# The wide multiply of the last attention's probabilities moved from VectorE to GpSimd

## The chip, the cores and the metric

One core of a Trainium2 chip runs the whole program. The metric is the device time in microseconds of one execution, as the median of several runs. All arithmetic is in f32.

## The reference, cut to what matters

The program is two blocks of layers one after the other on 256 tokens of width 1024: a first block with two mixers and two expert layers, and a second block with a recurrent layer and a sparse attention layer. The change touches only the attention of that last layer (`nsa_layer`). Per head it computes softmax probabilities of three branches and of a memory attention, and weighs them:

```python
sc = jnp.where(dist >= 0, sc - slope_b * dist, NEG_INF)
p = jax.nn.softmax(sc, axis=-1)
o = jnp.einsum('bgrqk,bgqkd->bgrqd', p, vg)
...
gates = jax.nn.sigmoid(gate_logits).reshape(b, s, g, r, 3)
o = gates[..., 0:1] * o_cmp + gates[..., 1:2] * o_slc + gates[..., 2:3] * o_win
...
y = jnp.concatenate([o * jax.nn.silu(z), ym * jax.nn.silu(zm)], axis=-1)
return x + (y @ w_out)
```

There are 16 heads of 64 channels, and 4 memory heads of 64 channels with 256 memory tokens. The sum behind it is a product with `w_out` and a last normalisation.

## The kernel before, in words

Each engine has its own order of instructions, written out by hand, and semaphores join them (`wait_ge` and `then_inc` through the class `Signal`). A stage ends when TensorE, VectorE and ScalarE have met (`Stage`); GpSimd and the loading queue don't take part in that meeting.

The last attention is `pair_attention`, called from `nsa_layer`. Its work is cut into 20 units, each for 128 queries and a pair of heads. The lower head of a pair uses the lower 64 rows of TensorE, the upper one the others. Units 0 to 7 are for the first 128 queries, with 128 keys; units 8 to 15 are for the second 128 queries, with 256 keys. Each has two parts a head (the two branches that use the full keys), so a unit holds 4 segments of probabilities: 4 x 128 = 512 or 4 x 256 = 1024 elements in each of 128 partitions. Units 16 to 19 are the memory heads, with one part a head and 256 keys: 2 x 256 = 512 elements, and no gates. The compressed branch is worked out for all units ahead of the loop (`cs`, `cT`).

What each engine does for a unit u (L numbers are those of the profile):

- TensorE, scores (L3189): two products into two banks, three units ahead of the rest.
- VectorE, `bias_and_low` (L3258): for each segment it adds the distances to the scores, writes the sum to `pair_probs` and keeps the smallest. The source is in PSUM, the biases in SBUF.
- ScalarE, `exps` (L3323): the exponential of each segment with its sum, two units ahead.
- VectorE, `normalize`: the reciprocal of the sums (L3267), times the gates where there are any (L3269), both 128 x 4 or 128 x 2 elements, and then the wide multiply of all segments by these weights, in place (L3273).
- TensorE (L3223): transposes of the segments in blocks of 128 x 128 against the identity, 4 in a small unit, 8 in a large one, 4 in a memory unit. The blocks of the lower head go to bank 4, those of the upper one to bank 5.
- ScalarE copies bank 4 (L3334) and VectorE bank 5 (L3306) to `probsT` (the trace names it hT, the tensor whose room it uses).
- TensorE: the product of the compressed branch (L3236) and the products with the values (L3242).
- VectorE, gating (L3313): the output in PSUM times the silu gate, into `nsa_yT`.

The order of the loop, by engine, in its pass u:

- TensorE waits until unit u is normalised and both copies of unit u-1 are done, transposes unit u, forms the products of unit u-1, and then the scores of unit u+3.
- VectorE copies bank 5 of unit u, normalises unit u+1, gates unit u-1, and does bias and low of unit u+3.
- ScalarE copies bank 4 of unit u and takes the exponentials of unit u+2.

`pair_probs` has four buffers, `probsT` two, and the scores two pairs of banks. GpSimd has no instruction in this stage. In front of the loop VectorE normalises unit 0 and then copies the transposed compressed probabilities (L3301), for which TensorE's first transposes wait. Behind the stage comes the product with `w_out` (`out_stage`, L872) and the final normalisation.

The two lines that matter most:

```python
step(nc.vector.reciprocal(w, sums))
nc.vector.tensor_tensor(d, d, wide.unsqueeze(2).to_broadcast([P, 2 * m, keys]), ALU.mult).then_inc(normal.up(), 1)
```

`step` lets VectorE wait for its own instruction before it goes on.

Of the kernel before, what the change touches and what calls it, by code (L numbers as in the profile page):

```python
# [20 lines left out]
ALU = mybir.AluOpType  # L21
# [3 lines left out]
P = 128  # L25
# [167 lines left out]
def program(nc, A, consts, dists, out, last_stage=None):  # L193
    with ExitStack() as ctx, ExitStack() as end:
# [102 lines left out]
        for layer in range(2):  # L297
            if layer == 0:
# [3 lines left out]
                w = A["even_w_in"][0]  # L302
# [38 lines left out]
        w = A["nsa_w_in_2"][0]  # L341
# [60 lines left out]
        def signal(name):  # L402

            s = signals.setdefault(name, None) or Signal(sem(name))
            signals[name] = s
            s.start = s.n
            return s
# [9 lines left out]
        gates = [memory_kv, sb(st_first, "gates1", [P, 2, D])]  # L417
# [2739 lines left out]
        def pair_attention(units, zeros, qT, cmp_kT, cmp_v, cmp_bias, gates):  # L3157

            n, AHEAD = len(units), 3
            with ExitStack() as st:  # L3160
# [9 lines left out]
                summed, done = signal("att_out_ready"), signal("att_tile_done")  # L3170
                c_scored, c_low, c_exp = signal("index_dots_ready"), signal("route_max_ready"), signal("route_exp_ready")
                c_norm, c_turned, c_in = signal("route_weighed"), signal("tiles_turned"), signal("cmp_hidT_ready")

                def segments(u):
                    return [(par, part) for par in range(2) for part in range(units[u]["parts"])]
# [8 lines left out]
                with Stage(whole, met) as block:  # L3184
# [65 lines left out]
                    def _(dve):  # L3250
                        def step(ins):
                            ins.then_inc(vector_steps.up(), 1)
                            dve.wait_ge(vector_steps.sem, vector_steps.n)
# [6 lines left out]
                            ins.then_inc(shifted.up(), 1)  # L3260

                        def normalize(u):
                            m, keys = units[u]["parts"], units[u]["keys"]
                            dve.wait_ge(exped.sem, exped.at(u + 1))
                            sums = total[:, u % 4, :].rearrange("p (h b) -> p h b", h=2)[:, :, 0:m]
                            w = weight[:, u % 4, :].rearrange("p (h b) -> p h b", h=2)[:, :, 0:m]
                            step(nc.vector.reciprocal(w, sums))  # L3267
                            if units[u]["gates"] is not None:
                                step(nc.vector.tensor_tensor(w, w, units[u]["gates"], ALU.mult))  # L3269
                            d = probs[:, u % 4, :, :] if m == 2 else probs[:, u % 4, 0::2, :]  # L3270
                            d = d[:, :, 0:keys]
                            wide = weight[:, u % 4, :] if m == 2 else weight[:, u % 4, 0::2]
                            nc.vector.tensor_tensor(d, d, wide.unsqueeze(2).to_broadcast([P, 2 * m, keys]), ALU.mult).then_inc(normal.up(), 1)  # L3273

                        nc.vector.memset(zeros[:, :], 0.0).then_inc(vector_steps.up(), 1)
                        dve.wait_ge(vector_steps.sem, vector_steps.n)
# [25 lines left out]
                        for u in range(n + 1):  # L3302
                            if u < n:
                                dve.wait_ge(turned.sem, turned.at(2 * u + 2))
                                blocks = units[u]["parts"] * (units[u]["keys"] // P)
                                nc.vector.tensor_copy(probsT[:, u % 2, 4:4 + blocks, :].rearrange("p i q -> p (i q)"), bank[5][:, 0:blocks * P]).then_inc(odd_in.up(), 1)  # L3306
                            if u + 1 < n:
                                normalize(u + 1)
                            if u >= 1:
                                w = u - 1  # L3310
                                dve.wait_ge(summed.sem, summed.at(w + 1))
                                dst, gate = units[w]["out"]
                                nc.vector.tensor_tensor(dst, bank[6 + w % 2][:, 0:P], gate, ALU.mult).then_inc(done.up(), 1)  # L3313
                            if u + AHEAD < n:
                                bias_and_low(u + AHEAD)

                    @block.scalar
                    def _(act):
# [159 lines left out]
```

## Time and profile before

| | |
|---|---|
| time, median of 3 runs | 2025.0 us (2023.58 to 2028.53) |
| time of the profiled execution | 2029.76 us |
| its span | 2027.9 us |
| mean granted TensorE clock | 0.915 of full speed |
| instructions | 26640 |
| busy: TensorE, VectorE, ScalarE, GpSimd | 1701.1, 607.0, 361.7, 73.9 us |
| HBM traffic | 571.41 MB read, 13.11 MB written |

The profile is of one execution. Its span is the time between the first and the last instruction; the time of the execution has 1.9 us more around it. PE is TensorE's matmul, PEld its weight load, DVE VectorE, ACT ScalarE, POOL GpSimd. Instructions of one engine are pipelined: a row's duration reaches from its start to its end, and the next can start before that end, so the way through an engine is best read from start to start. Windows and timelines give their times in us from the span's start. A release by several semaphores is put down to the last of them. The last attention's loop lies at 1924 to 1984 us.

### The profile page before, as it was taken

To read this page: it belongs to the slowest core of one execution; us is meant where nothing else is said; L and a number is where in the kernel's file an instruction comes from. 1 tells how busy PE (TensorE), PEld (TensorE's weight loads), DVE (VectorE), ACT (ScalarE), POOL (GpSimd) and SP (SyncE) were. 2 spreads that over 40 slices of the span, in tenths; PEclk is the share of its full clock that TensorE was granted. 3 is DMA by queue.
4 is the path that set the end of the run, shared out by engine and by line. 5 is a ranking of instruction groups with operands and counts; after the bars stand their busy time and mean duration, and the time that the engine had idled before them with its cause. 6 is when DMAs were issued, how large, how long until landed. Compare 5 with 4: busy or idle time off the path is not lost.

```text
span 2027.9 us, 26640 instructions
## 1 busy us (share of the span) xinstructions
PE 1701.1 (84%) x11324; PEld 1062.7 (52%) x11324; DVE 607.0 (30%) x1546; ACT 361.7 (18%) x817; POOL 73.9 (4%) x80
## 2 busy tenths in 40 slices
PE   6998779966767667899988877787699998999988
PEld 4756764533333334655545433353378884568753
DVE  2657643211111112571321111111142052311292
ACT  1113113100000001221410100000121132211271
POOL 0000100000000000000000000000100000000000
PEclk9997998989788889899898888888899999999899
DMA  9995326999999999664599999999984343056100
GB/s 353 377 301 208 84 84 249 395 428 429 427 429 428 428 428 408 220 247 189 193 426 423 428 427 430 423 428 428 424 297 165 125 171 114 1 176 210 53 1 32
DMA packets 142767, 582.35 MB, mean 287 GB/s; under 512 B 30940, under 2 KB 42332, under 8 KB 117984
## 3 DMA queue, kind: packets, MB, share of 16 engines
q1 hardware_dynamic: 113504, 558.49, 68.7%
q10 hardware_dynamic: 24000, 10.32, 2.0%
q0 software_dynamic: 5184, 12.43, 1.8%
q8 instruction: 57, 0.93, 0.2%
q14 instruction: 22, 0.18, 0.0%
HBM read 571.41 MB, written 13.11 MB: 288 GB/s over the span
## 4 chain that ended last, share of the span: by engine, by line
PE 50%; DMA 35%; DVE 7%; issue 2%; ACT 2%; PEld 1%; PEldq 1%; SPq 0%; DVEq 0%; ACTq 0%
DMA ring<-in_exp_w_dram 34%; PE bank L735 14%; PE bank L724 6%; PE bank L872 6%; PE bank L2133 5%; PE bank L2497 3%; PE bank L2487 2%; PE bank L2194 2%; PE bank L2139 1%; DMA ring<-in_ada_w_dram 1%; PE bank L1999 1%; DVE pair_probs L3273 1%; DVE pair_probs L3258 1%; PE bank L2004 1%; PEldq L167 1%
## 5 line engine op out<-in xcount | busy, mean ns | idle before, releaser
L2133 PE MATMUL bank<-ring,hidden_room 128*32 128x512 f32 x2032 | 291.6, 698 | 174.1 <-DMA ring<-in_exp_w_dram 172.0
L735 PE MATMUL bank<-hT,ring 128*128 128x256 f32 x1344 | 292.7, 380 | 2.6 <-ACTq L167 2.2
L735 PEld LDWEIGHTS bank<-hT,ring 128*128 128x128 f32 x1344 | 255.7, 191 | 38.5 <-issue 3.8
L2133 PEld LDWEIGHTS bank<-ring,hidden_room 128*32 128x32 f32 x2032 | 64.8, 120 | 326.2 <-DMA ring<-in_exp_w_dram 187.6
L2394 DVE COPY hidden_room<-bank 128x512 f32<-128x512 f32 x64 | 44.2, 691 | 517.8 <-PE bank L2133 517.8
L2194 PE MATMUL bank<-ring,hidden_room 128*32 128x256 f32 x1984 | 160.3, 478 | 45.9 <-DMA ring<-in_exp_w_dram 31.4
L2139 PEld LDWEIGHTS bank<-kc,hidden_room 128*128 128x128 f32 x1024 | 135.5, 206 | 72.7 <-issue 65.3
L2139 PE MATMUL bank<-kc,hidden_room 128*128 128x32 f32 x1024 | 142.8, 285 | 3.0 <-DVE hidden_room L2394 1.6
L2194 PEld LDWEIGHTS bank<-ring,hidden_room 128*32 128x32 f32 x1984 | 74.5, 130 | 99.6 <-issue 67.2
L2301 ACT COPY hidden_room<-bank 128x512 f32<-128x512 f32 x64 | 37.4, 585 | 476.5 <-PE bank L2133 476.5
L724 PE MATMUL bank<-ring,hT 128*128 128x512 f32 (+2 forms) x288 | 116.0, 564 | 0.0
L2105 POOL DMA_INDIRECT expert_out<-hidden_room,route_spots x60 | 58.5, 975 | 1156.3 <-DVE hidden_room L2407 1142.7
L724 PEld LDWEIGHTS bank<-ring,hT 128*128 128x128 f32 x288 | 55.4, 193 | 58.2 <-issue 54.1
L1896 PE MATMUL bank<-xn_kept,member 128*32 128x256 f32 x1024 | 70.9, 394 | 1.3 <-DVE member L1889 1.3
L2407 DVE TENSOR_TENSOR hidden_room<-bank,gate_quarters 128x256 f32<-128x256 f32 x64 | 27.2, 424 | 144.6 <-PE bank L2194 144.6
L1896 PEld LDWEIGHTS bank<-xn_kept,member 128*32 128x32 f32 x1024 | 37.2, 117 | 57.5 <-issue 46.4
L2305 ACT ACTIVATE hidden_room<-bank 128x128 f32<-128x128 f32 x64 | 17.7, 277 | 263.2 <-PE bank L2139 263.2
L872 PE MATMUL bank<-ring,hT 128*128 128x512 f32 x128 | 55.8, 594 | 2.9 <-DVEq L167 2.9
L436 PE MATMUL bank<-kc 128*128 128x256 f32 x218 | 56.5, 411 | 0.0
L2497 PE MATMUL bank<-ring,hT 128*128 128x512 f32 x128 | 56.3, 594 | 0.0
L436 PEld LDWEIGHTS bank<-kc 128*128 128x128 f32 x218 | 43.1, 205 | 13.1 <-issue 7.3
L2397 DVE TENSOR_TENSOR hidden_room<-bank,hidden_room 128x128 f32<-128x128 f32 x64 | 18.6, 291 | 102.9 <-PE bank L2139 102.9
(588 smaller groups left out, 1873.9 us busy)
## 6 DMA issues: line engine op xcount, KB each, us to landing
ring<-in_exp_w_dram SPq DMA_DIRECT2D x189, 2048.0 KB, 26.9
ring<-in_ada_w_dram SPq DMA_DIRECT2D x24, 2048.0 KB, 17.0
ring<-in_hawk_w_in_dram SPq DMA_DIRECT2D x15, 2048.0 KB, 9.2
ring<-in_even_w_in_dram SPq DMA_DIRECT2D x7, 2048.0 KB, 19.5
ring<-in_gla_w_in_dram SPq DMA_DIRECT2D x6, 2048.0 KB, 19.4
ring<-in_nsa_w_in_dram SPq DMA_DIRECT2D x5, 2048.0 KB, 7.9
ring<-in_even_w_out_dram SPq DMA_DIRECT2D x2, 2048.0 KB, 8.3
expert_out<-kc POOLq DMA_DIRECT2D x8, 512.0 KB, 9.2
```

What stands on the lines that cost most here:

```text
L436: nc.tensor.matmul(dst[:, 0:C_EARLY - 1], ident, kc[:, 0:C_EARLY - 1], start=True, stop=True)
L724: last = nc.tensor.matmul(pair[t][:, 0:n], src[:, k, t * P:(t + 1) * P], w[:, k, :], start=(k == 0), stop=(k == KD - 1))
L735: last = nc.tensor.matmul(pair[m // 2][0:rows, (m % 2) * T:(m % 2 + 1) * T], w[:, k, m * P:m * P + rows], src[:, k, :], start=(k == 0), st ...
L872: last = nc.tensor.matmul(bank[2 * half + t][:, :], src[:, k0 + k, t * P:(t + 1) * P], slot(c)[:, k, :], start=(k0 + k == 0), stop=(k0 + k ...
L1896: last = nc.tensor.matmul(dst[quarters[h], 0:QC], member[:, q, t, :], xn[:, t, h * QC:(h + 1) * QC], start=(t == 0), stop=(t == TT - 1))
L2105: pool.indirect_dma_start(spots, bass.IndirectOffsetOnAxis(ap=spot[:, e:e + 1], axis=0), own_y[:, e % 2, :], None, bounds_check=NQ * EXPER ...
L2133: last = nc.tensor.matmul(dst[quarters[k % NQ], :], own[:, q, k % 2, k // 2, :], w[:, k, :], start=(k < NQ), stop=(k >= KD - NQ))
L2139: last = nc.tensor.matmul(dst[:, f * CAP:(f + 1) * CAP], rows[:, f * P:(f + 1) * P], fold, start=True, stop=True)
L2194: last = nc.tensor.matmul(bank[5 + q][quarters[h], 0:QC], own_hidT[:, q, f, :], w2[:, f, h * QC:(h + 1) * QC], start=(f == 0), stop=(f == ...
L2394: nc.vector.tensor_copy(own_side.rearrange("p (f s) -> p f s", f=FT), bank[3][:, :].rearrange("p (s f) -> p f s", f=FT)).then_inc(side_cop ...
L2487: last = nc.tensor.matmul(dst, w[:, k, m * P:m * P + rows], hT[:, k, :], start=(k == 0), stop=(k == KD - 1))
L2497: last = nc.tensor.matmul(bank[i % 4][:, :], hT[:, k, t * P:(t + 1) * P], slot(c)[:, k, :], start=(k == 0), stop=(k == KD - 1))
```

## The change

VectorE makes the weights only and signals each unit's with a new signal (it takes up a semaphore that other stages use under the name `norm_inverse_ready`). For a unit with gates the signal is given by the multiply with the gates, for a memory unit by the reciprocal. The wide multiply, the same 20 in the same shapes and in place, goes to GpSimd, in a block of its own: for each unit it waits for the signal and gives the signal that the transposes wait for. Everything else, the order of the other engines included, stays.

```diff
--- before.py
+++ after.py
@@ -3170,6 +3170,7 @@
                 summed, done = signal("att_out_ready"), signal("att_tile_done")
                 c_scored, c_low, c_exp = signal("index_dots_ready"), signal("route_max_ready"), signal("route_exp_ready")
                 c_norm, c_turned, c_in = signal("route_weighed"), signal("tiles_turned"), signal("cmp_hidT_ready")
+                weighed = signal("norm_inverse_ready")
 
                 def segments(u):
                     return [(par, part) for par in range(2) for part in range(units[u]["parts"])]
@@ -3260,17 +3261,15 @@
                             ins.then_inc(shifted.up(), 1)
 
                         def normalize(u):
-                            m, keys = units[u]["parts"], units[u]["keys"]
+                            m = units[u]["parts"]
                             dve.wait_ge(exped.sem, exped.at(u + 1))
                             sums = total[:, u % 4, :].rearrange("p (h b) -> p h b", h=2)[:, :, 0:m]
                             w = weight[:, u % 4, :].rearrange("p (h b) -> p h b", h=2)[:, :, 0:m]
-                            step(nc.vector.reciprocal(w, sums))
-                            if units[u]["gates"] is not None:
-                                step(nc.vector.tensor_tensor(w, w, units[u]["gates"], ALU.mult))
-                            d = probs[:, u % 4, :, :] if m == 2 else probs[:, u % 4, 0::2, :]
-                            d = d[:, :, 0:keys]
-                            wide = weight[:, u % 4, :] if m == 2 else weight[:, u % 4, 0::2]
-                            nc.vector.tensor_tensor(d, d, wide.unsqueeze(2).to_broadcast([P, 2 * m, keys]), ALU.mult).then_inc(normal.up(), 1)
+                            if units[u]["gates"] is None:
+                                nc.vector.reciprocal(w, sums).then_inc(weighed.up(), 1)
+                            else:
+                                step(nc.vector.reciprocal(w, sums))
+                                nc.vector.tensor_tensor(w, w, units[u]["gates"], ALU.mult).then_inc(weighed.up(), 1)
 
                         nc.vector.memset(zeros[:, :], 0.0).then_inc(vector_steps.up(), 1)
                         dve.wait_ge(vector_steps.sem, vector_steps.n)
@@ -3314,6 +3313,16 @@
                             if u + AHEAD < n:
                                 bias_and_low(u + AHEAD)
 
+                    @block.gpsimd
+                    def _(pool):
+                        for u in range(n):
+                            m, keys = units[u]["parts"], units[u]["keys"]
+                            d = probs[:, u % 4, :, :] if m == 2 else probs[:, u % 4, 0::2, :]
+                            d = d[:, :, 0:keys]
+                            wide = weight[:, u % 4, :] if m == 2 else weight[:, u % 4, 0::2]
+                            pool.wait_ge(weighed.sem, weighed.at(u + 1))
+                            nc.gpsimd.tensor_tensor(d, d, wide.unsqueeze(2).to_broadcast([P, 2 * m, keys]), ALU.mult).then_inc(normal.up(), 1)
+
                     @block.scalar
                     def _(act):
                         def exps(u):
```

## Rows read from the trace of the kernel before

**Rows 1.** The page, part 1: busy time, share of the span and instructions of each engine.

```profile
PE 1701.1 (84%) x11324; PEld 1062.7 (52%) x11324; DVE 607.0 (30%) x1546; ACT 361.7 (18%) x817; POOL 73.9 (4%) x80
```

**Rows 2.** Windows: length, busy us and instructions by engine, PEclk, DMA share, GB/s.

```profile
1924.05:1984.30 60.25, 51.01 (x442) 34.39 (x441) 54.48 (x215) 39.58 (x148) 0.00 (x0) 0.98 0.00 1
...
1926.00:1929.00 3.00, 2.11 (x18) 1.42 (x18) 2.48 (x14) 2.50 (x11) 0.00 (x0) 1.00 0.00 0
...
1944.00:1947.00 3.00, 2.08 (x16) 1.14 (x13) 2.93 (x12) 2.22 (x9) 0.00 (x0) 1.00 0.00 0
...
1977.00:1980.00 3.00, 2.16 (x22) 1.33 (x20) 2.11 (x9) 1.66 (x6) 0.00 (x0) 1.00 0.00 0
...
1983.00:1986.00 3.00, 2.35 (x12) 1.36 (x9) 0.58 (x2) 0.00 (x0) 0.00 (x0) 0.50 0.17 31
```

**Rows 3.** Waits, 1915 to 1985 us: engine, line and releaser, us, times, longest.

```profile
PEld bank L3223 <- DVE pair_probs L3273: 18.2, 18, 1.8
```

**Rows 4.** Groups by line and form, VectorE, 1924 to 1985 us.

```profile
L3273 DVE TENSOR_TENSOR pair_probs<-pair_probs,pair_stat 128x1024 f32<-128x1024 f32 x8 | 9.8, 1224 | 0.3
...
L3273 DVE TENSOR_TENSOR pair_probs<-pair_probs,pair_stat 128x512 f32<-128x512 f32 x12 | 8.3, 691 | 0.4
```

**Rows 5.** Timeline, units of 128 keys: start, us, engine, line, operands, count [idle].

```profile
1925.79 0.63 PE L3223 MATMUL bank<-kc,pair_probs 128*128 128x128 f32 x4 [0.87 <-DVE gates L3301]
...
1926.45 0.42 DVE L3306 COPY hT<-bank 128x256 f32<-128x256 f32 x1 [0.81 <-PE bank L3223]
...
1927.19 0.69 DVE L3273 TENSOR_TENSOR pair_probs<-pair_probs,pair_stat 128x512 f32<-128x512 f32 x1
...
1927.94 0.66 PE L3223 MATMUL bank<-kc,pair_probs 128*128 128x128 f32 x4 [0.89 <-DVE pair_probs L3273]
...
1938.18 0.42 DVE L3306 COPY hT<-bank 128x256 f32<-128x256 f32 x1
```

**Rows 6.** Timeline, where the scores of 256 keys begin.

```profile
1937.28 0.65 PE L3223 MATMUL bank<-kc,pair_probs 128*128 128x128 f32 x4 [0.29 <-DVE pair_probs L3273]
...
1939.85 0.42 DVE L3258 CUSTOM_DVE_ANT_0 pair_probs<-bank,nsa_bias 128x256 f32<-128x256 f32 x1
...
1941.23 0.42 DVE L3306 COPY hT<-bank 128x256 f32<-128x256 f32 x1
```

**Rows 7.** Timeline, units of 256 keys.

```profile
1947.60 0.68 DVE L3306 COPY hT<-bank 128x512 f32<-128x512 f32 x1
...
1948.60 1.22 DVE L3273 TENSOR_TENSOR pair_probs<-pair_probs,pair_stat 128x1024 f32<-128x1024 f32 x1
...
1961.03 1.09 PE L3223 MATMUL bank<-kc,pair_probs 128*128 128x128 f32 x8 [0.32 <-DVE pair_probs L3273]
...
1963.30 1.13 PE L3189 MATMUL bank<-nsa_kT,nsa_qT 64*128 64x512 f32 x4
...
1970.60 1.22 DVE L3273 TENSOR_TENSOR pair_probs<-pair_probs,pair_stat 128x1024 f32<-128x1024 f32 x1
...
1971.88 1.09 PE L3223 MATMUL bank<-kc,pair_probs 128*128 128x128 f32 x8 [0.45 <-DVE pair_probs L3273]
...
1973.01 0.69 DVE L3306 COPY hT<-bank 128x512 f32<-128x512 f32 x1 [0.30 <-PE bank L3223]
```

**Rows 8.** Timeline, the last four units (memory heads, no gates).

```profile
1978.06 0.42 DVE L3306 COPY hT<-bank 128x256 f32<-128x256 f32 x1
...
1979.34 0.66 PE L3223 MATMUL bank<-kc,pair_probs 128*128 128x128 f32 x4 [0.84 <-DVE pair_probs L3273]
...
1980.03 0.42 DVE L3306 COPY hT<-bank 128x256 f32<-128x256 f32 x1 [0.55 <-PE bank L3223]
...
1980.56 0.69 DVE L3273 TENSOR_TENSOR pair_probs<-pair_probs,pair_stat 128x512 f32<-128x512 f32 x1
...
1982.06 0.42 DVE L3306 COPY hT<-bank 128x256 f32<-128x256 f32 x1 [0.61 <-PE bank L3223]
```

**Rows 9.** Groups by line and form, GpSimd, whole span.

```profile
L3465 POOL MEMSET const-float32-1.0<- 128x1 f32 x1 | 0.1, 105 | 0.0
```

## The prediction

> **What bounds the kernel now.** I read the page first: TensorE is busy 84% of the span, VectorE 30%, GpSimd 4% [rows 1]. Over the whole program that says little about this change, which touches only the last attention. So the second view is the busy time by windows. From the first wide multiply to the end of the stage, 60.25 us, VectorE is busy 54.48, TensorE 51.01, ScalarE 39.58 and GpSimd nothing, at a granted clock of 0.98 [rows 2]. VectorE is the fullest engine there, and this is what speaks for the change. The third view is the waits: 18 of TensorE's 20 groups of transposes were released by the wide multiply of L3273, 18.2 us in sum [rows 3]. That multiply is both a load on VectorE and a link of a loop that passes through TensorE: transposes of unit u, VectorE's copy of them (L3306), weights and wide multiply of unit u+1, transposes of u+1. The question is which of the two matters, so the fourth view is the timeline, read from the start of one copy to the start of the next.
>
> Two kinds of place appear. In units 0 to 5 the copies stand (1938.18 - 1926.45)/5 = 2.35 us apart [rows 5], in the large units (1973.01 - 1947.60)/7 = 3.63 us [rows 7], and these copies carry no idle time: VectorE runs behind its own order. The loop alone would be shorter. For a small unit: copy to wide multiply 1927.19 - 1926.45 = 0.74, wide multiply to transposes 1927.94 - 1927.19 = 0.75, transposes to copy 1926.45 - 1925.79 = 0.66 [rows 5]: 2.15. For a large one 1.00 + 1.28 + 1.13 = 3.41 [rows 7]. So the loop has 0.20 and 0.22 us of slack behind VectorE's order. What that order holds after the wide multiply, gating (L3313) and biases (L3258), is 2.35 - 0.74 - 0.69 = 0.92 and 3.63 - 1.00 - 1.22 = 1.41 us. The last four units are the other kind: from 1978.06 on the loop itself is the period, 1.97 us [rows 8].
>
> **The change, part by part.** (a) VectorE loses 20 wide multiplies, 12 of 0.691 and 8 of 1.224 us, 18.1 us in all [rows 4]. That is no gain by itself, since it pays only down to whatever comes next. (b) The weights stay where they were, behind the copy of unit u in VectorE's order; only the wait after the last of them goes, a few hundredths. Whatever GpSimd takes is therefore in the loop, with nothing beside it that TensorE could turn into an earlier transpose. (c) GpSimd's multiply. No GpSimd arithmetic is in the trace; its nearest row is a one-element memset of 0.105 us [rows 9], a fixed cost no larger than VectorE's. From the two forms of L3273, VectorE streams at (1224 - 691)/512 = 1.04 ns an element and has 0.16 us fixed [rows 4]. Lower bound: VectorE's own 0.69 and 1.22. Upper bound: the two inputs and the output go one after another, three passes, 0.16 + 3 x 0.53 = 1.76 and 0.16 + 3 x 1.07 = 3.36. I take two passes, the inputs in turn and the output beside them, the middle of the bounds as no row is nearer: 1.23 and 2.29. The Trainium skill (GPSIMD Engine Reference, section "Performance versus the Vector engine") speaks against the change: two-input work takes GpSimd 1.96 times VectorE's time (4497 against 2293 ns at 2048 elements). As an estimate by that page's ratio the multiplies would be 1.35 and 2.40, and the sum below 2.3 us higher. No row here shows it. (d) One hand-over more: VectorE to TensorE costs 0.75 - 0.69 = 0.06 [rows 5]; VectorE to GpSimd to TensorE is two. Between 0.06 more and 0.2 more; I take 0.10, because the memset's 0.105 says that starting GpSimd isn't free [rows 9]. From the start of the wide multiply to the transposes that makes 1.23 + 0.16 = 1.39 where it was 0.75, and 2.29 + 0.16 = 2.45 where it was 1.28.
>
> (e) The first multiply has cover. It starts at 1924.05 and TensorE's first transposes at 1925.79, held by another copy [rows 2, 5]: 1.74 us for 1.39. Without that cover it would cost its excess; a one-off start cost of GpSimd would show here. (f) No DMA and no other queue is moved; GpSimd's queue is empty in this stage [rows 2], and behind its waits stand only its own later multiplies. (g) VectorE's waiting grows: it now idles at the copy until the transposes are done. Behind the weights stand gating and biases, 0.92 or 1.41 us, and they have the time of GpSimd and the transposes, 1.39 + 0.66 or 2.45 + 1.13, if the scores are there in time (the relief rival works this out). ScalarE, 39.58 us busy for 20 units, works a unit ahead and stays covered.
>
> The sum goes by intervals between copies. 0 to 5: 0.74 + 1.39 + 0.66 = 2.79 for 2.35, five times, +2.2. 5 to 6: TensorE gives the scores late (transposes at 1937.28, bias at 1939.85, next copy 1941.23 [rows 6]); from their end, 1937.93, to the next copy it is 3.30, TensorE's doing, and replaces 3.05, +0.2. 6 to 8: 2.79 + (0.74 + 2.45 + 1.13) = 7.11 for 1947.60 - 1941.23 = 6.37 [rows 6, 7], +0.7. 8 to 15: seven times 1.00 + 2.45 + 1.13 = 4.58, so 32.1, for 1973.01 - 1947.60 = 25.4 [rows 7], +6.7: here lies most of it. 15 to 17: without the gates the copy-to-multiply way is 0.80, then 0.53; 0.80 + 1.39 + 0.67 and 0.53 + 1.39 + 0.67 make 5.45 for 5.05 [rows 7, 8], +0.4. 17 to 19: 2 x 2.59 for 4.00 [rows 8], +1.2. In all +11.4 us. Against the profiled execution (span 2027.9, time 2029.8) that is a span of 2039.3 and a time of 2041.2. The median shown is 2025.0, 4.8 below that execution; the sum is added to the median: 2036.4.
>
> **Rivals.**
> Relief (the other side: no slower, the sign of a gain). If GpSimd is about as fast as VectorE, the loop stays near 3.41 us and VectorE's order is 1.2 us shorter. What then decides is TensorE's order, with scores last: transposes begin at 1961.03, scores at 1963.30 and take 1.13 [rows 7], so they are done 1963.30 + 1.13 - 1962.12 = 2.31 us after the transposes' end; four biases follow, 1.38 us (1939.85 to 1941.23 [rows 6]). That is 3.69 for a large unit, against 3.63 now. So even then there is almost nothing to win, some tenths in the small units: 0 to -2 us, 2023 to 2025. It decides from the point where the multiply of 1024 elements with its hand-overs takes under 3.69 - 2.13 = 1.56 us. For it speaks VectorE's idle-free stretch and that VectorE's price is one of the two bounds; against it, that it needs GpSimd right at that bound.
> Three passes: each small loop +0.53, each large one +1.07 more, about 14 us in all: 2050.
> Clock. The stage now runs at the full level, 2.4 GHz, with TensorE busy 2.08 to 2.11 us of 3 in places; in the last units it was busy 2.16 of 3, and the granted clock was then 0.50, the 1.2 GHz level, at 1983 to 1986 [rows 2]. In the longer loop the same work is spread over 60.25 + 11.4 us, a share of 71% for 85%, like the stretch before that fall. If a quarter of the stage fell, TensorE's 51.0 us would grow by at most 12.8, of which some 9 in the loop: 2045. Against it: the stretches with 2.08 and 2.11 kept 1.00.
> Contention. VectorE's gating and biases would run while GpSimd multiplies. If they had to wait for it, the period would be 0.74 + 1.39 + 0.92 = 3.05 for 2.79 and 1.00 + 2.45 + 1.41 = 4.86 for 4.58, +0.3 in some 14 units, 4 us: 2040. The Trainium skill (SBUF — State Buffer, section "Who interferes with whom") would have GpSimd and VectorE exclude each other only for instructions of VectorE with two SBUF inputs or in a two-port mode; by that rule only L3269 could collide, and the order keeps it from doing so, and the 4 us would be nothing.
> That the change doesn't do what it says can hardly be: every transpose waits for the signal that only GpSimd now gives.
>
> **How the numbers follow.** Forecast 0.58; three passes 0.06, clock 0.15, contention 0.07, relief 0.14 (nearly all of it within the bound, the rest a gain). About 0.3%, 6 us, is what a measurement of this kernel can tell from no change. A little of the forecast's own spread (multiplies a third cheaper make +4) falls inside it too. So slower 0.84, same 0.14, faster 0.02. The lower end takes in multiplies of about 0.95 and 1.75 us, +4, 2029; the upper end takes in the clock and most of the way to three passes, 2048. Left out below is most of relief (0.13), above about 0.06.
>
> **What would show it.** Right: GpSimd 20 multiplies of about 1.2 and 2.3 us; TensorE's transposes released by GpSimd; copies 4.6 us apart in the large units and 2.8 in the small ones, with VectorE idle before them; VectorE's busy time in the stage down by 18 us. The loop is wrong if the copies stay 3.7 us apart while GpSimd's multiply takes over 1.6 us, for then it is not in the path. The price is wrong if the multiplies differ. Clock: PEclk below 0.9 between 1930 and 1990 us. Contention: VectorE's biases start when GpSimd ends, or last longer than 0.42 us. A start cost: the first multiply several times as long as the second.

## The result, and the profile after

The changed kernel takes 2031.8 us against 2027.4 for the kernel before on the same chip: a ratio of 1.0026 with an interval of 1.0015 to 1.0038, so 3.0 to 7.7 us longer. A second comparison gave 1.0030 (1.0019 to 1.0042). It is a small loss, about half of the +11.4 us that was forecast, and the time is inside the forecast's range of 2029 to 2048.

Whole executions scatter by several us, as work ahead of this stage does; at full clock the stage itself repeats to some hundredths. So from here on the measure is the loop: from TensorE's first transposes (L3223 before, L3224 after) to its first output product (L872). In the profile shown of before that is 1984.58 - 1925.79 = 58.79 us, with a stretch of lower clock at its end; in a second profile of before without that stretch it is 58.05. After it is 63.88, in a second profile 63.91. The difference of the loops at full clock, 63.88 - 58.05 = 5.8 us, is the change. For the loop of before at full clock there is this one profile.

The page of after, part 1 (for [rows 1]), and the loop as a window (for the first of [rows 2]):

```profile
PE 1687.8 (83%) x11324; PEld 1053.0 (52%) x11324; DVE 592.4 (29%) x1526; ACT 360.8 (18%) x817; POOL 101.5 (5%) x100
```

```profile
1926.05:1989.93 63.88, 49.53 (x436) 33.13 (x436) 39.37 (x194) 38.46 (x148) 26.57 (x19) 1.00 0.00 1
```

VectorE has the relief that the change aims at, 39.37 us busy in these 63.88, where it had 54.48 of 60.25 with the first multiply counted in [rows 2], and GpSimd is busy 26.57. No engine is full any more: TensorE does the same 49.5 us of work in 63.88. A stage in which every engine idles is bound by what they wait for from each other, and the waits say by what (us, times, longest):

```profile
PEld bank L3224 <- POOL pair_probs L3324: 25.4, 20, 2.0
...
PE bank L3224 <- POOL pair_probs L3324: 13.6, 16, 1.3
...
DVE hT L3305 <- PE bank L3224: 11.2, 16, 1.6
...
DVE pair_probs L3259 <- PE bank L3190: 8.3, 16, 0.8
```

For the one wait of [rows 3] there are three kinds now. TensorE waits for GpSimd (all 20 groups of transposes), VectorE waits for the transposes (16 times, 11.2 us), and VectorE waits for the scores (8.3 us). The first two are the loop. VectorE no longer runs without a pause; that the third wait doesn't bind is seen in the timeline below. The groups of GpSimd's multiply, against [rows 4]:

```profile
L3324 POOL TENSOR_TENSOR pair_probs<-pair_probs,pair_stat 128x1024 f32<-128x1024 f32 x8 | 15.1, 1892 | 17.2 <-DVE pair_stat L3272 17.2
...
L3324 POOL TENSOR_TENSOR pair_probs<-pair_probs,pair_stat 128x512 f32<-128x512 f32 x12 | 12.5, 1039 | 482.9 <-DVE pair_stat L3272 476.7 <-DVE pair_stat L3269 6.2
```

1.89 and 1.04 us where VectorE took 1.22 and 0.69. And a large unit in the timeline, against [rows 7]:

```profile
1961.66 0.69 DVE L3305 COPY hT<-bank 128x512 f32<-128x512 f32 x1 [0.35 <-PE bank L3224]
...
1962.71 1.89 POOL L3324 TENSOR_TENSOR pair_probs<-pair_probs,pair_stat 128x1024 f32<-128x1024 f32 x1 [2.23 <-DVE pair_stat L3272]
...
1962.80 1.13 PE L3190 MATMUL bank<-nsa_kT,nsa_qT 64*128 64x512 f32 x4
...
1963.97 0.42 DVE L3259 CUSTOM_DVE_ANT_0 pair_probs<-bank,nsa_bias 128x256 f32<-128x256 f32 x1 [0.77 <-PE bank L3190]
...
1964.66 1.09 PE L3224 MATMUL bank<-kc,pair_probs 128*128 128x128 f32 x8 [0.73 <-POOL pair_probs L3324]
...
1965.79 0.69 DVE L3305 COPY hT<-bank 128x512 f32<-128x512 f32 x1 [0.34 <-PE bank L3224]
```

From copy to copy it is 1965.79 - 1961.66 = 4.13 us: copy to GpSimd's start 1.05, GpSimd's start to the transposes 1.95, transposes to the copy 1.13. The four biases (L3259) start at 1963.97 and stand 0.34 to 0.36 us apart, so the last ends at 1965.43, before the next copy, and they don't bind. Of the 1.95 us, 1.89 are the multiply and 0.06 the hand-over.

### The profile page after: what moved, and what is told of

It is laid out like the page before. It is cut to its first block, busy times and chain, and to the rows that moved or that the text cites. A ratio compares the mean times of both kernels' runs of the same rounds, so it can differ in the third digit from the quotient of the medians.

```text
span 2032.3 us, 26642 instructions
## 1 busy us (share of the span) xinstructions
PE 1687.8 (83%) x11324; PEld 1053.0 (52%) x11324; DVE 592.4 (29%) x1526; ACT 360.8 (18%) x817; POOL 101.5 (5%) x100
## 4 chain that ended last, share of the span: by engine, by line
PE 51%; DMA 34%; DVE 6%; issue 3%; ACT 2%; POOL 1%; PEld 1%; PEldq 1%; DVEq 0%; ACTq 0%; SPq 0%; POOLq 0%
DMA ring<-in_exp_w_dram 31%; PE bank L735 14%; PE bank L724 6%; PE bank L872 6%; PE bank L2133 5%; PE bank L2497 3%; PE bank L2194 2%; PE bank L2487 2%; PE bank L2139 1%; DMA ring<-in_hawk_w_mem_kv_dram 1%; POOL pair_probs L3324 1%; DMA ring<-in_ada_w_dram 1%; DMA taken_rows<-expert_out,route_rows 1%; PE bank L1999 1%; PE bank L3224 1%
## 5 line engine op out<-in xcount | busy, mean ns | idle before, releaser
L2194 PE MATMUL bank<-ring,hidden_room 128*32 128x256 f32 x1984 | 154.0, 459 | 47.3 <-DMA ring<-in_exp_w_dram 31.6
L2139 PEld LDWEIGHTS bank<-kc,hidden_room 128*128 128x128 f32 x1024 | 131.3, 201 | 71.4 <-issue 63.5
L2139 PE MATMUL bank<-kc,hidden_room 128*128 128x32 f32 x1024 | 138.7, 281 | 3.0 <-DVE hidden_room L2394 1.6
L2194 PEld LDWEIGHTS bank<-ring,hidden_room 128*32 128x32 f32 x1984 | 72.6, 126 | 97.8 <-issue 61.9
L724 PEld LDWEIGHTS bank<-ring,hT 128*128 128x128 f32 x288 | 55.1, 192 | 58.5 <-issue 53.7
L872 PE MATMUL bank<-ring,hT 128*128 128x512 f32 x128 | 57.6, 609 | 3.0 <-DVEq L167 3.0
L3324 POOL TENSOR_TENSOR pair_probs<-pair_probs,pair_stat 128x512 f32<-128x512 f32 (+1 forms) x20 | 27.6, 1380 | 500.1 <-DVE pair_stat L3272 493.9
## 6 DMA issues: line engine op xcount, KB each, us to landing
ring<-in_gla_w_in_dram SPq DMA_DIRECT2D x6, 2048.0 KB, 19.9
```

What stands on the lines that cost most here:

```text
L724: last = nc.tensor.matmul(pair[t][:, 0:n], src[:, k, t * P:(t + 1) * P], w[:, k, :], start=(k == 0), stop=(k == KD - 1))
L872: last = nc.tensor.matmul(bank[2 * half + t][:, :], src[:, k0 + k, t * P:(t + 1) * P], slot(c)[:, k, :], start=(k0 + k == 0), stop=(k0 + k ...
L2139: last = nc.tensor.matmul(dst[:, f * CAP:(f + 1) * CAP], rows[:, f * P:(f + 1) * P], fold, start=True, stop=True)
L2194: last = nc.tensor.matmul(bank[5 + q][quarters[h], 0:QC], own_hidT[:, q, f, :], w2[:, f, h * QC:(h + 1) * QC], start=(f == 0), stop=(f == ...
L3324: nc.gpsimd.tensor_tensor(d, d, wide.unsqueeze(2).to_broadcast([P, 2 * m, keys]), ALU.mult).then_inc(normal.up(), 1)
```

## The experiments

Ratios are to the kernel before, with their intervals; loops are read as above. All edits are to the changed kernel unless it says otherwise.

**1. Where the time of GpSimd lies: one more instruction in it.**

```diff
+nc.gpsimd.tensor_tensor(extra[:, :, 0:keys], zeros[:, 0:keys].unsqueeze(1), wide[:, 0:1].unsqueeze(2).to_broadcast([P, 1, keys]), ALU.mult)
 nc.gpsimd.tensor_tensor(d, d, wide.unsqueeze(2)..., ALU.mult).then_inc(normal.up(), 1)
```

> The changed kernel with one more GpSimd instruction ahead of each wide multiply: a multiply of 128 or 256 elements of zeros into a spare tile, by the measured 1.66 ns an element and 0.19 us about 0.40 and 0.61 us. Loop theory: every bit of it lies in the loop. Copies 2.97 us apart in small units and 4.74 in large ones; the loop 63.9 + 8 x 0.40 + 12 x 0.61 = 74 us less what the step from unit 5 to 6 hides. Rival, that part of GpSimd's time is covered: under 70 us.

Measured: ratio 1.0067 (1.0045 to 1.0088), loop 76.5 us. (A version that did the whole multiply twice has no time: its spare tile needs 4096 bytes a partition, and 2432 were left. So the instruction added is a smaller one.) Undisturbed small units stood 2.93 us apart (2.57 without it) and large ones 4.70 (4.13): +0.36 and +0.57, for instructions whose durations are

```profile
L3325 POOL TENSOR_TENSOR pair_extra<-no_bias,pair_stat 128x256 f32<-128x256 f32 x12 | 7.4, 614 | 24.6 <-DVE pair_stat L3273 17.2 <-DVE pair_stat L3270 7.4
...
L3325 POOL TENSOR_TENSOR pair_extra<-no_bias,pair_stat 128x128 f32<-128x128 f32 x8 | 3.2, 400 | 477.8 <-DVE pair_stat L3273 477.8
```

and overlap the next by 0.04. The whole of it arrives in the period, but for the step from unit 5 to 6, which TensorE sets and which stays at 3.26. By these steps (6 small units at 0.36, 12 units at 0.57) the loop would be 63.9 + 9.0 = 72.9 us. It is 3.6 us longer than that and 2.5 longer than expected, and the windows (length, busy time by engine PE, PEld, DVE, ACT, POOL, then PEclk) show why:

```profile
1925.00:1930.00 5.00, 4.54 (x24) 3.30 (x23) 2.60 (x19) 2.01 (x10) 1.85 (x3) 0.50 0.00 0
...
1945.00:1965.00 20.00, 13.66 (x117) 9.19 (x118) 11.43 (x54) 10.26 (x36) 10.51 (x9) 1.00 0.00 1
...
1985.00:1996.00 11.00, 7.09 (x50) 4.82 (x48) 3.66 (x14) 2.26 (x9) 4.34 (x6) 0.69 0.00 0
```

The granted clock was at its 1.2 GHz level, 0.50, at the start, and 0.69 on the mean at the end; units there stood 3.4 to 3.7 us apart. The longest step, 5.46 us from unit 14 to 15, lies at 1975 to 1985, where it was 0.88 and then 0.78. Over the loop TensorE is busy 56.0 us for 49.5. So the clock rival exists as a mechanism, in a loop longer than the changed kernel's. In the changed kernel's two profiles PEclk is 1.00 over the loop.

**2. GpSimd's half of the work left undone, to test what stands behind it.**

```diff
-nc.gpsimd.tensor_tensor(d, d, wide..., ALU.mult)
+nc.gpsimd.tensor_tensor(d[:, 0:m, :], d[:, 0:m, :], wide[:, 0:m]..., ALU.mult)
```

> Leaves out the wide multiply of the upper head of each pair (its probabilities stay unnormalised); GpSimd does the lower head's half. The half should take GpSimd about 0.61 and 1.04 us where the whole took 1.04 and 1.89. TensorE's-order theory (scores last, biases behind them): the GpSimd loop falls to 1.05 + 1.09 + 1.13 = 3.27 us for a large unit, but the copies stand 3.7 us apart, the time from the transposes' end over products, scores and four biases; small units 2.3 us; time within 1 us of before, ratio 0.9995 to 1.0005, some 5 us under the changed kernel. Rival, that only the GpSimd loop and VectorE's load count: 3.27 us and 2.12 us, 4 us under before, ratio 0.998.

Measured: ratio 0.9987 (0.9969 to 1.0005), loop 54.99, which is 3.1 us under the undisturbed loop of before.

```profile
L3324 POOL TENSOR_TENSOR pair_probs<-pair_probs,pair_stat 128x512 f32<-128x512 f32 x8 | 8.3, 1039 | 18.4 <-DVE pair_stat L3272 18.4
...
L3324 POOL TENSOR_TENSOR pair_probs<-pair_probs,pair_stat 128x256 f32<-128x256 f32 x12 | 7.3, 612 | 487.6 <-DVE pair_stat L3272 480.7 <-DVE pair_stat L3269 6.9
```

The durations are the expected ones. The copies of the large units alternate: 3.28, 3.70, 3.33, 3.64, 3.33, 3.27, 3.28. So neither theory holds alone, and the ratio's interval takes in both forecasts. The late scores do hold up a copy: the last of four biases starts at 1954.34 and the copy right behind it at 1954.69, though the transposes had begun at 1953.19. But the scores of the next pass start at 1955.46, 2.27 us after those transposes as always, so they are not late by it, while the late copy pushes the next transposes back to 1956.83; that pass is back at 3.33. The mean is 3.40, so the bound that my relief rival used, 3.69 us for every large unit, adds 0.12 a unit to the loop's 3.28 and not 0.41.

**3. The price itself: is the spread input cheap?** Both inputs dense:

```diff
-nc.gpsimd.tensor_tensor(d, d, wide..., ALU.mult)
+nc.gpsimd.tensor_tensor(d, d, d, ALU.mult)
```

> The changed kernel with GpSimd's multiply reading two dense inputs (the probabilities times themselves) instead of the probabilities and one weight spread over a segment; the weighting is left out. It tells whether the spread input is why GpSimd took 1.04 and 1.89 us where the Trainium skill (GPSIMD Engine Reference, Performance versus the Vector engine) has 1.96 times VectorE's time. If so: 1.2 to 1.35 and 2.25 to 2.4 us, large units 4.5 to 4.6 us apart, the loop 68 to 71 us. If a spread input costs as much as a dense one: 1.04 and 1.89 us again, the loop 63.9 us.

Measured: loop 63.88, ratio 1.0044 (1.002 to 1.0068).

```profile
L3324 POOL TENSOR_TENSOR pair_probs<-pair_probs 128x1024 f32<-128x1024 f32 x8 | 15.1, 1893 | 17.2 <-DVE pair_stat L3272 17.2
...
L3324 POOL TENSOR_TENSOR pair_probs<-pair_probs 128x512 f32<-128x512 f32 x12 | 12.5, 1039 | 485.7 <-DVE pair_stat L3272 479.4 <-DVE pair_stat L3269 6.2
```

The same to a nanosecond or two. The input that repeats one weight is neither cheaper nor dearer. From the lengths 256, 512 and 1024 (0.61, 1.04, 1.89 us) GpSimd streams at 1.66 ns an element with 0.19 us fixed, and its durations are 1.5 times VectorE's and not 1.96 times. That a recorded duration is also time on the engine is shown by experiment 1, where it arrives in the period. (Here the two inputs are the same addresses; two different dense tiles were not tried.)

**4. Contention: both engines at the same work.** GpSimd does the lower head of each pair, VectorE the upper one:

```diff
+dve.wait_ge(weighed.sem, weighed.at(u + 1))
...
+nc.vector.tensor_tensor(d, d, wide.unsqueeze(2).to_broadcast([P, m, keys]), ALU.mult).then_inc(normal_too.up(), 1)
...
+pe.wait_ge(normal_too.sem, normal_too.at(u + 1))
```

> The wide multiply shared: GpSimd does the lower head of each pair (0.61 and 1.04 us, as measured where the upper head was left out), VectorE the upper head at the same time (0.42 and 0.69 us), the rest as in the changed kernel. Without contention: GpSimd's half is the longer one, so the loop from the first transposes to the output product is that of the run with the upper head left out, 55.0 us, plus at most 1 where VectorE's order binds; under before's 58.8; ratio 0.998 to 0.999. If an instruction of VectorE with two inputs in SBUF and one of GpSimd exclude each other (the page's rule of the contention rival): the two halves go one after the other, 1.1 and 1.8 us, large units 4.0 us apart, the loop 61 to 63 us, ratio 1.001 to 1.003, and the start of one is at the end of the other in the timeline, or its duration holds the wait.

Measured: ratio 1.0004 (0.9986 to 1.0022), loop 59.69. That is 4.7 us more than the run without the upper half, where at most 1 was expected without contention, and less than the 61 to 63 us expected if the two halves exclude each other in full. The groups (durations in ns stand behind the comma) and one large unit:

```profile
L3331 POOL TENSOR_TENSOR pair_probs<-pair_probs,pair_stat 128x512 f32<-128x512 f32 x8 | 12.3, 1544 | 17.5 <-DVE pair_stat L3274 17.5
...
L3331 POOL TENSOR_TENSOR pair_probs<-pair_probs,pair_stat 128x256 f32<-128x256 f32 x12 | 10.2, 850 | 486.6 <-DVE pair_stat L3274 480.1 <-DVE pair_stat L3271 6.4
...
L3279 DVE TENSOR_TENSOR pair_probs<-pair_probs,pair_stat 128x512 f32<-128x512 f32 x8 | 5.5, 691 | 0.3
...
L3279 DVE TENSOR_TENSOR pair_probs<-pair_probs,pair_stat 128x256 f32<-128x256 f32 x12 | 5.1, 424 | 0.4
```

```profile
1955.53 0.69 DVE L3279 TENSOR_TENSOR pair_probs<-pair_probs,pair_stat 128x512 f32<-128x512 f32 x1
...
1955.57 1.55 POOL L3331 TENSOR_TENSOR pair_probs<-pair_probs,pair_stat 128x512 f32<-128x512 f32 x1 [2.24 <-DVE pair_stat L3274]
...
1956.14 0.28 DVE L3319 TENSOR_TENSOR nsa_yT<-bank,nsa_zT 128x128 f32<-128x128 f32 x1
...
1957.18 1.09 PE L3226 MATMUL bank<-kc,pair_probs 128*128 128x128 f32 x8 [0.39 <-POOL pair_probs L3331]
```

GpSimd's half of 512 elements takes 1.54 us where it took 1.04 alone, and its 256 elements 0.85 for 0.61, while VectorE's multiply of 512 elements lasts what it lasts alone, 691 ns [rows 4]. VectorE's multiply starts at 1955.53 and ends at 1956.22; GpSimd's starts 0.04 us later in the record and ends at 1957.12, 0.90 after VectorE's end. In the 0.65 us that the two ran together GpSimd lost 0.50. Large units stand 3.78 us apart, which is the loop's 3.28 and these 0.50. The gating (1956.14) and the biases, which read one input from PSUM and one from SBUF, cost it nothing: in the changed kernel they run beside it and its multiplies last 1.89 us every time, as they do in the other orders below with other neighbours. This is what the Trainium skill says (SBUF — State Buffer, section "Who interferes with whom"): the two engines exclude each other where VectorE has two SBUF inputs. The trace agrees on which instructions collide. It doesn't have them one after the other in full: 0.15 of the 0.65 us was not lost.

**5. The multiply's place in the order.** The weights of unit u+2 at the end of pass u, behind the biases:

```diff
+                        normalize(1)
                         for u in range(n + 1):
...
-                            if u + 1 < n:
-                                normalize(u + 1)
...
                             if u + AHEAD < n:
                                 bias_and_low(u + AHEAD)
+                            if u + 2 < n:
+                                normalize(u + 2)
```

> The changed kernel with the weights of unit u+2 made at the end of pass u, behind the biases, instead of weights of u+1 behind the copy of u, so that GpSimd's multiply is ahead of the transposes by most of a pass. Loop theory: GpSimd drops out of the loop, the large units go to TensorE's own work, 3.4 to 3.5 us apart, the small ones to about 2.1, the memory units to about 1.7; some 10 us under the changed kernel and 4 to 5 under before, ratio about 0.998. Rival, that GpSimd is in the way by its speed or by contention and not by its place: ratio stays at 1.002 or above. Rival, that the exponentials are not ready in time: VectorE idles before the reciprocal (L3271) and the gain over the changed kernel is under 5 us.

Measured: ratio 0.9983 (0.9966 to 1.0001), loop 54.81. GpSimd's multiplies are as long as before and the loop is 9.1 us shorter than the changed kernel's. So at that speed the place in the order decides between loss and gain; experiment 2 has the other half: at the old place multiplies of 0.61 and 1.04 us gain too (there with half of the work left out). The waits show that TensorE still waits for GpSimd in part:

```profile
PEld bank L3224 <- POOL pair_probs L3325: 15.7, 18, 1.7
...
PE bank L3224 <- POOL pair_probs L3325: 4.8, 8, 0.9
```

and the large units alternate between 3.43 and 3.80 us. The timeline has the reason, a chain over two passes: scores, biases, weights, GpSimd, transposes:

```profile
1951.33 1.13 PE L3190 MATMUL bank<-nsa_kT,nsa_qT 64*128 64x512 f32 x4
...
1952.51 0.42 DVE L3259 CUSTOM_DVE_ANT_0 pair_probs<-bank,nsa_bias 128x256 f32<-128x256 f32 x1 [0.77 <-PE bank L3190]
...
1953.89 0.17 DVE L3271 RECIPROCAL pair_stat<-pair_stat 128x4 f32<-128x4 f32 x1
...
1954.35 1.89 POOL L3325 TENSOR_TENSOR pair_probs<-pair_probs,pair_stat 128x1024 f32<-128x1024 f32 x1 [1.91 <-DVE pair_stat L3272]
...
1956.29 1.09 PE L3224 MATMUL bank<-kc,pair_probs 128*128 128x128 f32 x8 [0.41 <-POOL pair_probs L3325]
```

The same order with the multiply on VectorE (the kernel before with this edit alone):

> The kernel before with the same earlier normalisation, but the wide multiply still on VectorE. VectorE-order theory: VectorE's work is the same, 2.35 and 3.63 us a unit, so the copies stay as far apart as before; only the last four units, where the loop itself was the period, gain 0.3 us each; ratio 0.999 to 1.000. Rival, that the loop's place alone mattered: large units 3.45 us apart, ratio 0.998.

Measured: ratio 0.9989 (0.9975 to 1.0004), loop 56.76, large units 3.72 us apart as before. As expected, the large units gain nothing in their steady part and the end of the loop does (2.29 for 3.42 us at unit 15, 1.33 and 1.23 for 1.96 and 1.97 at the last two); some steps got longer (3.45 for 2.92 us from unit 6 to 7), and 1.3 us are left in all.

Two other orders lost. The weights ahead of the biases:

> As the version with the weights of unit u+2 made at the end of pass u, but ahead of the biases of u+3 and not behind them. That version's large units alternated between 3.43 and 3.80 us, and its trace shows the chain scores, biases, weights, GpSimd, transposes over two passes. Theory: with the weights ahead of the biases that chain is cut and TensorE's own work of 3.43 us is what is left in each large unit; small units about 2.0; the loop 52.5 to 53.5 us against 54.8, ratio to before 0.997. Rival, that ScalarE's exponentials come too late for that order: VectorE idles before the reciprocal and the biases slide, loop 55 us or more.

Measured: ratio 1.0024 (1.0003 to 1.0044), loop 61.93. My theory is wrong and the rival right: the exponentials come too late.

```profile
DVE pair_stat L3271 <- ACT pair_probs L3333: 18.5, 14, 1.6
...
ACT pair_probs L3333 <- DVE pair_stat L3259: 17.7, 15, 1.6
```

VectorE waits 18.5 us for ScalarE and ScalarE 17.7 us for VectorE's biases, which now stand behind that wait; the large units are 3.90 us apart. TensorE's scores ahead of its products, in the changed kernel's order for VectorE:

> The changed kernel with TensorE's scores of unit u+3 ahead of the products of unit u-1. Theory: the large units are bound by the loop through GpSimd (4.13 us) and not by when the scores come, so nothing but the step from unit 5 to 6 (3.26 us) gets shorter, by 0.5 us: ratio against before as the changed kernel's, 1.002 to 1.003. Rival, that late scores hold VectorE up in the changed kernel too: copies under 4.0 us apart and a ratio of 1.001 or less.

Measured: ratio 1.0048 (1.0027 to 1.0069), loop 66.17. The large units keep their 4.13 us, so the scores do not hold them. The step from unit 5 to 6 did not get shorter by 0.5, it got longer, 3.65 for 3.26, as did every second small one (2.70 for 2.57). The outputs come later in this order, and VectorE waits for them at the gating with the biases behind it, 19.9 us in all where the changed kernel had 3.5 (the wait, and one large unit's gating):

```profile
DVE nsa_yT L3312 <- PE bank L3246: 19.9, 18, 1.5
...
1958.07 0.29 DVE L3312 TENSOR_TENSOR nsa_yT<-bank,nsa_zT 128x128 f32<-128x128 f32 x1 [1.54 <-PE bank L3246]
```

Not all of its 2.3 us over the changed kernel is the order's: 1.1 us lie behind the copy of unit 18, where the granted clock fell:

```profile
1985.00:1990.00 5.00, 3.48 (x21) 2.59 (x22) 1.10 (x4) 0.37 (x1) 0.82 (x1) 0.66 0.00 0
```

**6. Both ends of the order moved.** Scores behind the transposes, and VectorE in the order copy, biases of u+3, weights of u+2, gating of u-1 (the edit in short, by calls):

```diff
 transposes(u)
+scores(u + 3)
 products(u - 1)
-scores(u + 3)
...
 copy(u)
-normalize(u + 1)
-gating(u - 1)
 bias_and_low(u + 3)
+normalize(u + 2)
+gating(u - 1)
```

> GpSimd's multiply in a new order: TensorE forms the scores of unit u+3 right behind the transposes of u, VectorE does copy of u, biases of u+3, weights of u+2, gating of u-1. In the version with early weights alone the large units stood 3.6 us apart on the mean, held by a chain over two passes (scores last, biases, weights, GpSimd, transposes). Theory: with the scores first that chain is 5.9 us for two passes and TensorE's own work, 3.43 us a large and 2.03 us a small unit, is what is left; the loop from the first transposes to the output product 51 to 53 us against 54.8 (early weights) and 58.05 (before), ratio to before 0.996 to 0.998. Rival, that ScalarE (copy and four exponentials, 2.7 us a large unit) or the late gating binds: loop over 54 us.

Measured: ratio 0.9974 (0.996 to 0.9988), loop 53.68, 4.4 us under before and 10.2 under the changed kernel. It has the shortest loop here; in whole times it isn't told apart from the early weights of experiment 5 (0.9983). It is 0.7 us over the expected loop: the large units are 3.52 us apart for 3.43, as TensorE's weight loads of L3240 pause there, 7.2 us in 14 places, which the waits put down to issue. The window and the wait that is left of GpSimd's:

```profile
1920.65:1974.33 53.68, 51.73 (x437) 33.57 (x437) 38.31 (x193) 37.92 (x148) 26.58 (x19) 1.00 0.00 1
```

```profile
PEld bank L3224 <- POOL pair_probs L3325: 3.5, 5, 1.1
```

TensorE is busy 51.73 of 53.68 us: it is the bound now. Its busy time is 2.3 us up on before's 49.40, which goes with its own new order and not with GpSimd, as the next version has it too (51.99). The same order without GpSimd:

> The same new order with the wide multiply left on VectorE. Theory: VectorE's work is again the bound, 2.35 us a small and 3.65 us a large unit, so the loop is 55.5 to 57 us, about 4 over the same order with GpSimd and 1 to 2 under before. Rival, that the order alone does it and GpSimd's relief is worth nothing: within 1 us of the version with GpSimd.

Measured: ratio 0.9981 (0.9966 to 0.9997), loop 56.95. In the stage GpSimd is worth 3.3 us in this order, where in the old one it cost 5.8, and the order alone gives 1.1; by the times of the whole the two are not told apart, since the intervals overlap.

**7. The kernels again.**

> The kernel before, a second profile. The first one has the granted clock at the 1.2 GHz level at 1983 to 1987 us and an output product of 36.6 us, where all versions of the changed kernel have 34.6 at full clock. If the fall belongs to this kernel, it is there again, with the output product at 36.6; if it is a matter of one execution, 34.6. The loop from the first transposes to the output product should be 58.8 us again, or 58.1 without the fall.

The chain's entry for the output product, of this run:

```profile
1977.44 34.62 PE bank L872 x80
```

and its loop as a window:

```profile
1919.39:1977.44 58.05, 49.40 (x437) 33.14 (x437) 53.12 (x213) 39.62 (x148) 0.00 (x0) 1.00 0.01 1
```

Loop 58.05, output product 34.62 us for 36.59: the clock's fall in the first profile of before did not come again, so it isn't in every execution of this kernel. For the changed kernel:

> The changed kernel beside the others of this call, a second profile. The loop should be 63.9 us again, 5.8 over the 58.05 of before's undisturbed profile, and the ratio to before 1.002 to 1.004.

Measured: 1.0030 (1.0019 to 1.0042), loop 63.91.

## Why the prediction was right, and where it was off

**The bound and the loop.** Right. The transposes are released by GpSimd, VectorE idles before its copies, and an instruction added to GpSimd arrives in the period whole (experiment 1). VectorE's busy time in the loop is down from 53.12 (the window under 7) to 39.37 us, by 13.8 and not by the 18 forecast. The other rows of VectorE sum to 46.1 us in the loop of before and 46.3 after, so no work was added. But in before each instruction begins ahead of its neighbour's end (the first bias at 1927.80, the multiply until 1927.88), overlapping time counts once, and with the pauses much of the overlap is gone.

**The sum.** Right in its form and twice too large. The term mis-sized is GpSimd's multiply with its hand-over, which I took as two passes, 1.39 and 2.45 us to the transposes; they measured 1.09 and 1.95. By intervals, forecast and measured: 0 to 5, 2.79 and 2.57 us each; 5 to 6, 3.30 and 3.26; 6 to 8, 7.11 and 6.43; 8 to 15, 32.1 and 28.9; 15 to 17, 5.45 and 5.22; 17 to 19, 5.18 and 4.72. Those differences make 1.1 + 0.0 + 0.7 + 3.2 + 0.2 + 0.5 = 5.7, within 0.1 us of what lies between 11.4 and 5.8. With the measured 1.09 and 1.95 us, and 0.05 for the hand-over from VectorE (copy to GpSimd's start 1.05 where copy to multiply was 1.00), my intervals become 2.54, 6.41, 28.9, 4.95 and 4.68: each within 0.1 us of the measured one, but for 15 to 17, where 5.22 were measured and part of the time is TensorE's own work.

**The forecast time.** It is nearer than the sum, in part by luck. The 11.4 us were added to a median of 2025.0 from three runs, and twelve runs of the kernel before gave 2027.4. On that base the forecast would be 2038.8, 7.0 us above what was measured, and the low end of the range 2031.4, just under it.

**Two passes or the page's ratio.** The inputs do not go one after the other in full: 1.66 ns an element lies between VectorE's 1.04 and the 2.08 that I assumed. The Trainium skill's ratio of 1.96 (GPSIMD Engine Reference, section "Performance versus the Vector engine") was further off than my middle of the bounds; measured are 1892/1224 = 1.55 and 1039/691 = 1.50. (The 2.3 us that I gave for that ratio's effect counts all 20 units; over the intervals of the sum it is 2.1.)

**The first multiply.** Its cover held, and there was no start cost, after 465 us in which GpSimd had nothing to do:

```profile
1924.66 1.03 POOL L3324 TENSOR_TENSOR pair_probs<-pair_probs,pair_stat 128x512 f32<-128x512 f32 x1 [465.03 <-DVE pair_stat L3272]
1927.51 1.04 POOL L3324 TENSOR_TENSOR pair_probs<-pair_probs,pair_stat 128x512 f32<-128x512 f32 x1 [1.81 <-DVE pair_stat L3272]
```

**Relief.** It didn't occur, as GpSimd's 1.89 us with the hand-overs lie above the 1.56 where I had it decide. The floor that I gave for it was too high (experiment 2): with 1.04 us for a large unit, which is under my lower bound of 1.22, the loop is 3.1 us under before, and I had allowed 0 to 2. One reading behind it was also wrong. The 3.63 us a large unit and "no idle time" are a mean of two kinds: five steps of 3.72 (for instance 1958.75 to 1962.47) in which VectorE's order is the period, and the last two of 3.41 and 3.42, where the copy waits 0.30 us for the transposes [rows 7] and the loop of 3.41 is the period. So VectorE's order had 0.31 us over the loop and not 0.22, and 1.50 us behind the multiply and not 1.41. The sum doesn't use these; the contention rival's 4.86 would be 4.95.

**Clock.** Not in the changed kernel: PEclk 1.00. It did come in the longer loops of experiment 1 and of the scores-first order (66.2 us), at places that differ, the end of the loop in both. The fall that made me weigh it, in the profile of before, did not come again in its second one (experiment 7). It made that profile 0.7 us longer in the loop and 2.0 longer in the output product, which in after is

```profile
1989.93 34.62 PE bank L872 x80
```

so these two profiles differ by 63.88 - 58.79 = 5.1 us in the loop and by 3.1 with the output product, where the change makes 5.8. Their whole spans (2027.9 and 2032.3) differ by 4.4, with the scatter ahead of the stage in it: a difference of two single spans is no measure of this change.

**Contention.** Not in the changed kernel, where the order keeps the two-input instruction of VectorE (L3272) apart from GpSimd's; real where the order doesn't (experiment 4).

**The chances.** 0.84 on slower by over 0.3% was too sure. The two ratios, 1.0026 and 1.0030, lie on that bound, with intervals that exclude no change at all, and with the price of the multiply open between no loss at all and 2050 us, the part of the cases that lies near the bound deserved more than 0.14.

## What to carry to other kernels

Here VectorE was 90% busy in a stage and also a link of its loop, and its relief gave nothing back while the work went to a slower engine at the same place in the order; at a place where the slower engine has a pass of time it paid (5.8 us lost in the old order; 4.4 won under the kernel before in the new one, of which the order alone gives 1.1). Read the period from one instruction to its next occurrence, and split it in start-to-start steps; busy shares don't tell which steps are in series. When an order is changed, ask for each wait what stands behind it: three orders that looked alike gave loops of 54.8, 61.9 and 53.7 us.

## What the runs showed of the hardware that I had not expected

GpSimd's two-input f32 multiply costs 0.40, 0.61, 1.04 and 1.89 us for 128, 256, 512 and 1024 elements in each of 128 partitions, with a spread input; for 512 and 1024 elements it costs the same when both inputs are the same dense tile. Beside a VectorE multiply with both inputs in SBUF it is held up by 0.5 of that one's 0.69 us, and VectorE isn't held up at all. A hand-over, from the end of one record to the start of the next, takes 0.07 to 0.09 us from VectorE's weights to GpSimd in the changed kernel, and 0.05 to 0.06 from GpSimd to TensorE, where VectorE to TensorE took 0.06.
